# V's first weights as float32 over ScalarE's queue with VectorE casts, tile 1's x loaded right behind tile 0's, and halo statistic and spatial constants moved later

## The diff under test

V's weights for the first group come as float32 in four DMAs over ScalarE's queue into the third x buffer, which is free at that time, and VectorE casts them row block by row block into ring slot 0. Both tiles' x and the halo's x go out on SyncE's queue in one sequence without the wait for V's weights, and the first cast of the convolution's weights on GpSimd's queue waits for the first DMA of tile 1's x. (`("X", 1, 1)` is written by it, `("X", 1, 3)` by the second one.) The halo's norm stands behind V of tile 0, the spatial constants behind the convolution's second half of tile 0. The constant products ahead fall from 170 to 120, and 36 are put between V's channels; V of tile 1 goes channel by channel in three PSUM banks in place of two. The scheduler's estimates of DMA times change with it.

```diff
-            q_free = {"sp": 4.0, "pool": 8.0, "act": 4.0, "pe": 0.0, "dve": 0.0}
+            q_free = {"sp": 5.0, "pool": 8.0, "act": 5.0, "pe": 0.0, "dve": 0.0}
...
-                    left = op.nbytes / (225e3 if t < 24.0 else 295e3)
+                    left = op.nbytes / (320e3 if op.eng != "pool" else 295e3)
...
                       reads=list(reads), writes=[("X", xb, 2 * j), ("X", xb, 2 * j + 1)], dma_key=("xl", xb, j),
-                      nbytes=4 * 128 * 2 * MT)
+                      nbytes=4 * 128 * 2 * MT, seq=m < 2)
...
                     pe_group(banks, [(PS[banks[t]][:, :], HT[:, hm, k, t * 128:(t + 1) * 128], WV[:, k, 512:1024],
                                       k == 0, k == 7) for t in range(4)],
-                             reads=[("HT", hm, k), ("Wv", k // 2), ("Wq", 0, 2), ("Wq", 0, 3)])
+                             reads=[("HT", hm, k), ("Wv", k), ("Wq", 0, 2), ("Wq", 0, 3)])
+                    if k in (1, 3, 5):
+                        pe_group(6, [(PS[6][:, 0:128], ONESD[:, :], ONESD[:, :], True, True)] * 12, reads=[("const0",)])
             if m == 1:
                 for k in range(8):
-                    pe_group(banks[0:2], [(PS[banks[t]][:, :], HT[:, hm, k, t * 128:(t + 1) * 128], WV[:, k, 512:1024],
-                                           k == 0, k == 7) for t in range(2)],
+                    pe_group(banks[0:3], [(PS[banks[t]][:, :], HT[:, hm, k, t * 128:(t + 1) * 128], WV[:, k, 512:1024],
+                                           k == 0, k == 7) for t in range(3)],
...
-        S.add("sp", lambda e: e.dma_start(out=XH, in_=xh), writes=[("YB", 0)], dma_key=("misc", 4), nbytes=131072)
         load_x(0)
+        S.add("sp", lambda e: e.dma_start(out=XH, in_=xh), writes=[("YB", 0)], dma_key=("misc", 4), nbytes=131072, seq=True)
         for kh in range(4):
-            S.add("pool", lambda e, kh=kh: e.dma_start(out=RING[0][:, 2 * kh:2 * kh + 2, 512:1024],
-                                                       in_=wv[:, 2 * kh:2 * kh + 2, :]),
-                  writes=[("Wv", kh)], dma_key=("cast", 0, 4 + kh), nbytes=4 * 128 * 1024, seq=True)
-        load_x(1, reads=[("Wv", 2)])
+            S.add("act", lambda e, kh=kh: e.dma_start(out=X[2][:, 2 * kh:2 * kh + 2, :], in_=wv[:, 2 * kh:2 * kh + 2, :]),
+                  writes=[("X", 2, 2 * kh), ("X", 2, 2 * kh + 1)], dma_key=("vl", kh), nbytes=4 * 128 * 1024)
+        for k in range(8):
+            S.add("dve", lambda e, k=k: e.tensor_copy(out=RING[0][:, k, 512:1024], in_=X[2][:, k, :]),
+                  reads=[("X", 2, k)], writes=[("Wv", k)], dur=0.45)
+        load_x(1)
         for (i, q) in ((0, 0), (1, 2), (1, 0), (0, 1), (1, 3), (1, 1), (2, 0), (2, 1)):
-            cast_quarter(i, q, [("X", 1, 3)] if (i, q) == (0, 0) else [])
+            cast_quarter(i, q, [("X", 1, 1)] if (i, q) == (0, 0) else [])
...
-        pe_group(SBANK, [(PS[SBANK][:, 0:128], ONESD[:, :], ONESD[:, :], True, True)] * 170, reads=[("const0",)],
+        pe_group(SBANK, [(PS[SBANK][:, 0:128], ONESD[:, :], ONESD[:, :], True, True)] * 120, reads=[("const0",)],
                  seq=False)
...
             if g == 0:
-                halo_norm()
                 norm1(mA, "dadadada", pe_sum=2)
                 stage1_v(mA)
+                halo_norm()
                 norm1(mB, "dddddddd", pe_sum=2)
                 stage1_v(mB)
                 conv(mA, (0, 1))
                 conv(mB, (0, 1))
+                conv(mA, (2, 3))
                 spatial_consts()
-                conv(mA, (2, 3))
                 y_norm(mA, "a")
                 stage1_su(mA)
```

More of the change, by code:

```diff
@@ L239, in build_program @@
     wst_d = nc.dram_tensor("wst", [128, 8, 128], F32, kind="ExternalInput").ap()
+    wv = nc.dram_tensor("wv", [128, 8, 512], F32, kind="ExternalInput").ap()
     w_in = nc.dram_tensor("w_in", [D, 2560], F32, kind="ExternalInput").ap()
@@ L249, in build_program @@
     pieces = [None, (cut(w_in[:, 0:1024]), 1024), (cut(w_in[:, 1536:2048]), 512), (cut(w_out), 1024)]
-    wx, wv = cut(w_in[:, 1024:1536]), cut(w_in[:, 2048:2560])
+    wx = cut(w_in[:, 1024:1536])
     for p in range(4):
@@ L514, in stage1_v @@
                                       k == 0, k == 7) for t in range(4)],
-                             reads=[("HT", hm, k), ("Wv", k // 2), ("Wq", 0, 2), ("Wq", 0, 3)])
+                             reads=[("HT", hm, k), ("Wv", k), ("Wq", 0, 2), ("Wq", 0, 3)])
+                    if k in (1, 3, 5):
+                        pe_group(6, [(PS[6][:, 0:128], ONESD[:, :], ONESD[:, :], True, True)] * 12, reads=[("const0",)])
             if m == 1:
                 for k in range(8):
-                    pe_group(banks[0:2], [(PS[banks[t]][:, :], HT[:, hm, k, t * 128:(t + 1) * 128], WV[:, k, 512:1024],
-                                           k == 0, k == 7) for t in range(2)],
-                             reads=[("HT", hm, k)] + [("Wv", q) for q in range(4)] + wk(0, (2, 3)))
+                    pe_group(banks[0:3], [(PS[banks[t]][:, :], HT[:, hm, k, t * 128:(t + 1) * 128], WV[:, k, 512:1024],
+                                           k == 0, k == 7) for t in range(3)],
+                             reads=[("HT", hm, k)] + [("Wv", q) for q in range(8)] + wk(0, (2, 3)))
             for u in range(2):
@@ L523, in stage1_v @@
                     bank = banks[t]
-                    if m > 1 or (m == 1 and u == 1):
+                    if m > 1 or (m == 1 and t == 3):
                         pe_group(bank, [(PS[bank][:, :], HT[:, hm, k, t * 128:(t + 1) * 128], WV[:, k, 512:1024],
                                          k == 0, k == 7) for k in range(8)],
-                                 reads=[("HT", hm, k) for k in range(8)] + [("Wv", q) for q in range(4)] + wk(0, (2, 3)))
+                                 reads=[("HT", hm, k) for k in range(8)] + [("Wv", q) for q in range(8)] + wk(0, (2, 3)))
                     if m < 2:
@@ L986, in _host_inputs @@
         "wst": np.ascontiguousarray(wst),
+        "wv": np.ascontiguousarray(f(inp["w_in"][0])[:, 2048:2560].reshape(8, 128, 512).transpose(1, 0, 2)),
         "w_in": f(inp["w_in"][0]),
```

## What the kernel has to compute

```python
h = rmsnorm(x, norm1_g[l])
p = jnp.einsum('bsd,de->bse', h, w_in[l])     # (B, S, 2560): b_gate, c_gate, xc, u, v (512 each)
y_a = b_gate * causal_depthwise_conv(c_gate * xc, conv_w[l])      # width 3
v = layernorm(v, gmlp_ln_g[l], gmlp_ln_b[l])
y_b = u * spatial_gating(v, gmlp_ws[l], gmlp_bs[l])   # 128x128 per head, chunk-causal, plus a bias
y = jnp.concatenate([rmsnorm(y_a, ...), rmsnorm(y_b, ...)], axis=-1)
x = x + jnp.einsum('bse,ed->bsd', y, w_out[l])
h2 = rmsnorm(x, norm2_g[l])
a = jax.nn.relu(jnp.einsum('bsd,df->bsf', h2, w_up[l]))
x = x + jnp.einsum('bsf,fd->bsd', a * a, w_down[l])
return rmsnorm(x, final_g)
```

## The kernel as it stood

| | |
|---|---|
| time, median | 1338.8 us |
| the profiled execution's own time | 1339.38 us |
| its span, slowest core (all: 1334.1 to 1337.8) | 1337.8 us |
| TensorE busy | 1317.7 us (98%) |
| VectorE busy | 790.3 us (59%) |
| ScalarE busy | 514.7 us (38%) |
| TensorE's idle time in the first 120 us, by releaser | DMA of `w_in` 3.0, BIAS 2.6, HT 1.8, constants 1.7 us |
| GpSimd's DMA queue | 96.47 MB, 49.1% of 16 engines' span |
| hardware DMA queue | 34.50 MB, 8.9% |

### One profiled run, no edit

One profiled execution on the slowest core, in us unless ns is written; L12 is line 12 of the kernel. 1 busy time (PEld: TensorE's weight loads), 2 busy tenths in 40 slices (PEclk: granted clock), 3 DMA queues, 4 the chain that ended last, 5 costly groups with the idle time before them and its releaser, 6 DMA issues.

```text
span 1337.8 us, 19233 instructions; the slowest of 8 cores (1334.1 to 1337.8 us)
## 1 busy us (share of the span) xinstructions
PE 1317.7 (98%) x6559; PEld 608.6 (45%) x6559; DVE 790.3 (59%) x1347; ACT 514.7 (38%) x927; POOL 52.2 (4%) x64
## 2 busy tenths in 40 slices
PE   7999999999999999999999999999999999999997
PEld 5444444444444444444444444444444444444445
DVE  3689534535488845453657973644466785463356
ACT  4436411405464723040555461422336555121134
POOL 2000000000000000000000000000000000000000
PEclk9999999999999999999999999999999999999999
DMA  7954698444823479844590449976186056974003
GB/s 172 157 81 57 100 172 142 64 63 64 186 36 52 76 105 163 173 68 60 103 182 0 64 69 151 190 122 88 23 158 115 1 82 96 161 154 76 1 1 126
DMA packets 70959, 132.20 MB, mean 99 GB/s; under 512 B 2256, under 2 KB 22864, under 8 KB 70864
## 3 DMA queue, kind: packets, MB, share of 16 engines
q0 software_dynamic: 59328, 96.47, 49.1%
q1 hardware_dynamic: 11536, 34.50, 8.9%
HBM read 210.66 MB, written 16.78 MB: 170 GB/s over the span
## 4 chain that ended last, share of the span: by engine, by line
PE 92%; DMA 4%; DVE 1%; ACT 1%; issue 1%; DVEq 0%; POOL 0%; ACTq 0%; SPq 0%; POOLq 0%
PE PS L323 92%; DMA X<-xT 2%; DMA oT<-X 1%; DMA RING<-w_in 1%; ACT VH L537 0%; DVE HT L411 0%; ACT VH L534 0%; DVE ATY L399 0%; DVE X L399 0%; DVE X L794 0%; DVE ATY L473 0%; ACT VH L566 0%; DVE BNS L529 0%; DVE RL L719 0%; DVE BIAS L846 0%
## 5 line engine op out<-in xcount | busy, mean ns | idle before, releaser
L323 PE MATMUL PS<-HT,RING 128*128 128x512 bf16 x3072 | 678.4, 379 | 1.7 <-ACT VH L566 1.5
L323 PE MATMUL PS<-ATY,RING 128*128 128x512 bf16 (+2 forms) x2688 | 561.2, 369 | 3.9 <-DVE BIAS L846 2.6
L323 PEld LDWEIGHTS PS<-HT,RING 128*128 128x128 bf16 x3072 | 297.5, 98 | 359.6 <-issue 4.4
L323 PEld LDWEIGHTS PS<-ATY,RING 128*128 128x128 bf16 x2688 | 258.6, 98 | 300.6 <-issue 4.5
L687 DVE TENSOR_TENSOR X<-PS,X 128x512 f32<-128x512 f32 x312 | 213.6, 690 | 243.5 <-PE PS L323 242.1
L722 ACT ACTIVATE ATY<-RL 128x512 bf16<-128x512 f32 x256 | 160.8, 629 | 378.2 <-DVE RL L719 374.7
L719 DVE SCALAR_TENSOR_TENSOR RL<-PS,RSF 128x512 f32<-128x512 f32 x256 | 176.4, 690 | 189.9 <-PE PS L323 171.5
L390 DVE TENSOR_TENSOR SACC<-SACC,SQF 128x512 f32<-128x512 f32 x158 | 108.2, 685 | 11.8 <-ACT SQF L385 8.7
L385 ACT ACTIVATE SQF<-X 128x512 f32<-128x512 f32 x153 | 94.3, 624 | 39.3 <-DVE X L687 19.6
L407 ACT ACTIVATE HT<-X,PRM 128x512 bf16<-128x512 f32 x116 | 79.9, 715 | 66.7 <-DMA X<-xT 41.3
L385 ACT ACTIVATE SACC<-X 128x512 f32<-128x512 f32 x23 | 14.3, 620 | 172.6 <-PE PS L323 166.7
(11 more groups left out here) (96 smaller groups left out, 443.8 us busy)
## 6 DMA issues: line engine op xcount, KB each, us to landing
RING<-w_up POOLq DMA_DIRECT2D x16, 2048.0 KB, 17.9
RING<-w_down POOLq DMA_DIRECT2D x16, 2048.0 KB, 18.1
X<-xT SPq DMA_DIRECT2D x32, 512.0 KB, 9.7
oT<-X SPq DMA_DIRECT2D x28, 512.0 KB, 4.1
RING<-w_in POOLq DMA_DIRECT2D x9, 1024.0 KB, 17.2
RING<-w_out POOLq DMA_DIRECT2D x4, 2048.0 KB, 20.5
RING<-w_in POOLq DMA_DIRECT2D x3, 2048.0 KB, 17.3
RING<-w_in POOLq DMA_DIRECT2D x8, 512.0 KB, 18.0
```

Source lines behind the costliest of these rows:

```text
L323: ins = e.matmul(o, lhsT=l, rhs=r, start=st, stop=sp)
```

## Expected

The prediction took TensorE, busy for 98% of the span, as the bound. It summed 4 us ahead of the convolution and 3 us at bank 7 to 7 us, 1332 us; it gave no range, only 1341 us for the opposite case.

## On the chip

About level: a run takes 0.38% less time than it did.

The changed kernel takes 1333.9 us against 1339.3 us in runs beside it: the ratio is 0.9962 with a 95% interval of 0.9948 to 0.9977, some 5 us or 0.4% faster. Times in this document are medians over all executions, and ratios leave out those in which the cores of a die ran at a lower clock. The spans of the eight cores in the two profiles fell from a mean of 1336.1 to 1330.0 us.

A forecast was written before the change was run, and what follows sets the result against it.

The forecast's parts named there:

- two places in the first 75 us: The way to the convolution, 4 us, and the wait for BIAS in bank 7, about 3 us: nearly all that can be won.
- The wait for BIAS in bank 7 goes: At the halo's products: the 2.65 us wait and half-speed products go with the spatial constants moved, about 3 us less later costs.
- The convolution starts 4 us earlier, near 34 us: Ahead of the convolution, which began at 38.26 us: start near 34 us, 4 us won, part of the clock's loss included.
- Tile 1's x lands 4 us earlier (24.5 instead of 28.5): Front loads: tile 1's x, 2.1 MB in 7 us, follows at once and lands near 24.5 us instead of 28.5.
- the convolution's weights start some 8 us earlier: Loads ahead of the convolution: its weights start about 8 us earlier.
- The halo no longer stands in front: VectorE ahead of tile 1's casts: seven halo operations, 2.38 us from 24.00 on, no longer stand there.
- The convolution's weights don't become the limit: At the convolution's start: its weights, started about 8 us earlier, shouldn't become the limit.
- The strongest way to the other side: Front loads get in each other's way, tile 1's x and convolution weights land late, bank 7's wait only moves: 1341 us.
- the sum of 7 us: Whole kernel: 4 us ahead of the convolution plus 3 us at the wait for bank 7, giving 1332 us.
- the place given 3: The wait of 2.65 us for BIAS in bank 7 and the half-speed products behind it: about 3 us won.
- the place given 4: The way to the convolution, with its loads, casts and halo operations: 4 us won.

## Review

### Why the prediction was right, and where its sum was not

The kernel became about 5 us faster (ratio 0.9962) mainly because the spatial constants moved behind the second half of tile 0's convolution. Done alone on the kernel before, that move took the time from 1339.5 to 1335.6 us (ratio 0.9970), and it shortened the stretch from the halo's first products to the output projection from 58.7 to 54.2 us in the mean of the cores. All the rest of the change with the constants put back took 1335.5 us, but with an order in which only 1.8 of those 4.5 us came back.

Point by point:

- **TensorE is the bound, and two places in the first 75 us count.** Right. From the output projection to the end both kernels take the same, 1233.2 and 1232.8 us in the mean of the cores; what is won ahead of it reaches the end whole.
- **The wait for BIAS in bank 7 goes, and with it the products at half speed: about 3 us.** Right in mechanism, too small. Before, the halo's second products waited 2.65 us for VectorE to read the constants' sums out of the only statistics bank, the granted clock then stood at 0.65 over 70 to 74 us, and 16 products took 4.59 us. After, there is no wait, the clock stays at 1.00, and they take 3.61. Measured: 4.5 us. The forecast's own rows gave 2.65 us of wait and 1.1 of lost clock, and it took off a part for what the constants would cost in their new place; they cost 0.25 us there, since VectorE reads them while TensorE goes on in other banks. It also read the one core on which the lost clock cost least: its products took 4.59 us, those of the other cores 4.75 to 5.30, and from the halo's first products to the output projection it took 58.2 us, the others 58.5 to 58.8.
- **The convolution starts 4 us earlier, near 34 us.** This is the term that was mis-sized: 2.2 us in the mean of the cores (37.2 to 35.0), and 1.3 by the halo's products. The forecast had x of tile 0 and V's float32 weights, 4.3 MB, landing near 17.5 us, and tile 1's x complete 7 us later, at 24.5. The bytes came nearly so fast: the cores had moved 4.2 MB by 17.5 us in the mean. But products wait for the last piece of each tile, and the transfers came in turn. V's last weights landed at 19.8 us (20.0 before) and tile 0's last x at 21.0, where it had landed at 16.3 before; by then 5.0 MB had moved, a part of tile 1's x among it. Tile 1's x was complete at 27.6 us, 1.3 earlier than before (28.9). With the loads put back as they were, tile 0's last x is cast at 16.6 us, in the changed kernel at 21.1; with half of V's bytes left out it is cast at 17.2 and the convolution starts 2.2 us earlier than in the changed kernel; with tile 1's x held back until 16.2 us it is still cast at 20.5. So the cost is in the main V's float32 beside tile 0's x; what tile 1's x, queued right behind, adds to it is not settled.
- **Tile 1's x lands 4 us earlier (24.5 instead of 28.5), and the convolution's weights start some 8 us earlier.** The 28.5 was the moment at which GpSimd's next casts went out on one core. They waited for the second of tile 1's four x DMAs and not for the last, which landed at 30.5 us on that core; and in the mean of the cores they went out at 26.1 us. After the change they go out at 24.4, 1.7 us earlier.
- **The halo no longer stands in front.** The forecast charged 2.38 us of halo operations ahead of tile 1's casts. On the core that it read, tile 1's first x landed only at 26.3 us, as these operations ended, so they held nothing up there; on four other cores they held the first cast up by 1.3 to 1.6 us. With the halo's norm in front again the kernel took 0.9968 of the time before, which its interval (0.9956 to 0.9980) doesn't part from the change. What gave back 0.9 of the 2.2 us is another thing, which the forecast did not have: under the new loads the program's scheduler put tile 1's statistic behind 16 of the convolution's products in place of eight, and the fourth group then waits 0.75 us for ScalarE to free a bank. From the convolution's start to the halo's products that makes 7.9 us in place of 7.0. It is 7.9 with the halo in front too, and with the old loads it is 7.0 again on all cores but one.
- **The convolution's weights don't become the limit.** Right: after the change, no wait of TensorE's in the first 120 us is for them.
- **The strongest way to the other side** had the loads in each other's way and the wait for bank 7 only moved. The first half of it happened in part: tile 0's last x was cast 4.7 us later, and the front kept 1.3 of its 4 us. The second half did not happen, and decides the sign.

So the sum of 7 us was met with about 5 to 6, made up the other way round: 4.5 from the place given 3, and 1.3 (uncertain by 0.9) from the place given 4. That the total came close is partly luck, as the two terms were off in opposite directions. The load path, the larger part of the code changed, is worth too little to be told from nothing: with the old loads and all else changed the kernel took 1334.3 us, a ratio of 0.9965.

The Trainium skill, Trainium Kernel Development and Optimization, Key Constraints, says that DMAs from SyncE's, ScalarE's and GpSimd's queues run on the same 16 engines and interleave, and that a second issuing engine saves only issue time. This trace agrees: those engines' share is 0.94 to 1.01 from 10 to 25 us after the change, and tile 0's x slows down when V's float32 comes beside it on another queue. The Trainium skill, DMA: Bandwidth & Descriptors, Bandwidth, gives about 358 GB/s to a core when both cores of an HBM domain stream; the 264 to 294 GB/s of the eight cores here, over 15 us with the DMA engines nearly full, stay below it, and the measurement decides.

### What to carry to other kernels

When a PSUM bank serves several small jobs in turn, look at what stands behind the job that a slow engine has to read out: moving that job past the next user of the bank cost two lines here and gave 4.5 us of TensorE's time, wait and clock together. When transfers run side by side, forecast when the last piece of each one lands, and not only when their bytes together are through: here the total was near the forecast, and the one tile that was needed first came 4.7 us later than before. Look at the order that a scheduler made of an edit before reading a cause into it: an order that looked like the halo's doing came with the loads. Read a landmark on all cores before pricing it: the front of one core differed from the mean by 2 to 3 us here, as much as most terms of the sum.

### What the runs showed of the hardware

- A wait of 2.65 us of TensorE's was followed by a granted clock of 0.65 over the next stretch of 4 us; a wait of 1.38 us at the same place, in the changed kernel with the constants put back, by no fall (1.00).
- With V's weights cast by GpSimd's DMAs (2.10 MB read, 1.05 MB written) beside it, tile 0's last x was cast at 16.2 to 16.6 us in the mean of the cores in three kernels; with all of V as float32 on ScalarE's queue (2.10 MB read and written) at 20.5 to 21.5 in four. V's own last part landed at 19.9 to 20.1 us in the three and at 19.4 to 20.5 in the four. So what changed is which transfer came through first; that the doubled writes set the pace is not shown, and the layout of V's rows in HBM changed too.
- From the halo's first products to the output projection the eight cores of the changed kernel agree to 0.01 us (54.20 or 54.21), as nothing waits there, while the convolution's start on the same cores varies from 31.8 to 37.1 us in one execution of the changed kernel. The cores' fronts differ with their first loads: tile 1's last x landed at 24.4 us on the core that started the convolution at 31.8, and at 29.0 on the one that started it at 37.1. The slowest core sets the time.
